# Moving one set of transposes ahead of a matmul unit in a feed-forward pipeline on Trainium2

## The chip, the cores and the metric

The kernel runs on one core of one Trainium2 chip. The metric is the device time of one execution in microseconds. The core has five instruction streams that meet only at semaphores: TensorE (PE in the profile, its weight loads PEld), VectorE (DVE), ScalarE (ACT), GpSimd (POOL) and SyncE (SP), which here issues most of the transfers.

## The reference

The program is a two-layer decoder trunk on 256 tokens of width 1024, in float32. Layer 0 is a retention mixer and a dense SwiGLU; layer 1 is a state-space mixer (S5) and a SwiGLU in which each token goes to 2 of 8 experts. The part that matters here is the SwiGLU, of width 3584, once dense and once for each expert:

```python
def _swiglu(h, w_gate, w_up, w_down):
    return (jax.nn.silu(h @ w_gate) * (h @ w_up)) @ w_down
```

## The kernel before

**Precision.** Each float32 product is made of three fp32r products: a weight is split into a high part (ScalarE copies it to `weights_hi`) and a low part (VectorE subtracts, `weights_lo`), an activation likewise, and TensorE adds hi x hi, hi x lo and lo x hi (`product3`).

**Units.** The weights come in units of 128 x 2048 values (1 MB). SyncE loads unit n into one of six buffers (`weights_raw`), ScalarE splits the high part, VectorE the low part, each into one of three buffers, and TensorE uses the unit and raises `used`. The split of unit n needs unit n - 3 used; the load of unit n needs the low split of unit n - 6 done. Each engine works through the units in their order, and what else it has to do stands at fixed places between them, by the unit's number.

**A feed-forward stage** (`ffn`, one on each engine with the same numbering) has seven steps (s = 0 to 6) of 512 columns of the width of 3584. Step s has two gate units, two up units and two down units. The down units of a step come a step later, so that their activations can be made ready meanwhile. The order of the 42 units is: step 0: gate 0, 1, up 2, 3; step 1: gate 4, 5, up 6, 7, down of step 0 8, 9; step 2: gate 10, 11, and so on; the down units of step 6 are 40, 41. In the dense stage there are two tiles of 128 tokens, in the stage of the experts one, with at most 128 rows gathered for the expert.

**Between them**, for step 0:
- ScalarE applies silu to the gate rows in PSUM after units 0 and 1, ahead of its split of unit 4 (line 832, into `silu_of_gate`).
- VectorE multiplies it with the up rows in PSUM into `act_rows`, ahead of its split of unit 6, when units 2 and 3 are used (lines 1088 to 1095). I call this the product of the gate and the up rows.
- TensorE transposes `act_rows` in four (dense: eight) 128 x 128 pieces (`turn`, `turn_rows`, line 1533) into the banks of the up rows.
- ScalarE copies these to `act_transposed_hi` ahead of its split of unit 7, and VectorE the rest to `act_transposed_lo`, behind its split of unit 6 and ahead of that of unit 7.
- The up units of step 1 wait for that (they write the same banks), and the down units of step 0 read it.

For the steps from 1 on, `turn(s)` stands between the two down units of the step before. The experts are expert 0, then a loop over experts 1 to 6, then expert 7. The wait of VectorE ahead of the product is, in its own `ffn`:

```python
if i in mult_at:
    s = s0 + mult_at[i]
    dve.wait_ge(silu_done, count(s + 1, e, STEPS))
    dve.wait_ge(used, count(u0 + ffn_first(mult_at[i]) + 4, e, FFN_UNITS))
```

where `mult_at` holds `ffn_first(s) + 6`, which is unit 6 for step 0, and the split of unit i follows behind it.

Of the kernel before, what the change touches and what calls it, by code (L numbers as in the profile page):

```python
# [120 lines left out]
def ffn_first(s):  # L121

    return 0 if s == 0 else 6 * s - 2
# [17 lines left out]
def trunk(nc, A, consts, out):  # L141
    with ExitStack() as ctx:
# [163 lines left out]
        def gate_banks(tts):  # L306
            return list(range(tts))

        def up_banks(tts):
            return list(range(tts, 2 * tts))  # L310
# [116 lines left out]
        def count(static, e=None, per=0):  # L427

            return static if e is None else e * per + static
# [1022 lines left out]
        def _(pe):  # L1452
# [12 lines left out]
            def rows_unit(n, half, banks, x_hi, x_lo, e=None, norm_i=None):  # L1465

                split_ready(n, e)
                hi = w_hi[:, n % SPLIT, :].rearrange("p (k n) -> p k n", k=4)
                lo = w_lo[:, n % SPLIT, :].rearrange("p (k n) -> p k n", k=4)
                for k in range(4):  # L1470
                    kt = 4 * half + k
                    x_ready(norm_i, kt)
                    for t, bank in enumerate(banks):
                        cols = slice(t * P, (t + 1) * P)
                        ins = product3(PS[:, bank, :], x_hi[:, kt, cols], x_lo[:, kt, cols], hi[:, k, :], lo[:, k, :],
                                       kt == 0, kt == KT - 1)
                ins.then_inc(used, 1)
# [17 lines left out]
            def out_unit(n, half, tts, a_hi, a_lo, first, last, e=None):  # L1495

                split_ready(n, e)
                hi = w_hi[:, n % SPLIT, :].rearrange("p (k n) -> p k n", k=2)
                lo = w_lo[:, n % SPLIT, :].rearrange("p (k n) -> p k n", k=2)
                for k in range(2):  # L1500
                    ft = 2 * half + k
                    for t in range(tts):
                        for dh in range(2):
                            c = slice(dh * 512, dh * 512 + 512)
                            ins = product3(PS[:, out_bank(t, dh), :], a_hi[:, t, ft, :], a_lo[:, t, ft, :],
                                           hi[:, k, c], lo[:, k, c], first and ft == 0, last and ft == FT - 1)
                ins.then_inc(used, 1)
# [21 lines left out]
            def turn_rows(banks):  # L1529

                for t, bank in enumerate(banks):
                    for ft in range(FT):
                        ins = nc.tensor.transpose(PS[:, bank, ft * P:(ft + 1) * P],  # L1533
                                                  act_rows[:, t, ft * P:(ft + 1) * P], ident)
                return ins

            def ffn(u0, s0, tts, x_hi, x_lo, e=None, after_up0=None, each=None, before_last=None):
                def turn(s):
                    pe.wait_ge(mult_done, count(s0 + s + 1, e, STEPS))
                    turn_rows(up_banks(tts)).then_inc(act_t_done, 1)  # L1540

                def down(s, half, i):
                    if half == 0:
                        pe.wait_ge(act_lo, count(s0 + s + 1, e, STEPS))
                    out_unit(u0 + i, half, tts, ht_hi[s % 2], ht_lo[s % 2], s == 0, s == STEPS - 1, e)

                for s in range(STEPS):
                    f0 = ffn_first(s)
                    if s0 + s:
                        pe.wait_ge(silu_done, count(s0 + s, e, STEPS))  # L1550
                    for half in range(2):
                        rows_unit(u0 + f0 + half, half, gate_banks(tts), x_hi, x_lo, e,
                                  1 if u0 == FFN_U0 and s == 0 else None)
                        if s == 1 and half == 0:
                            turn(0)
                    if s0 + s:
                        pe.wait_ge(act_lo, count(s0 + s, e, STEPS))
                    for half in range(2):
                        rows_unit(u0 + f0 + 2 + half, half, up_banks(tts), x_hi, x_lo, e)
                    if s == 0:  # L1560
                        if after_up0:
                            after_up0()
                        continue
                    down(s - 1, 0, f0 + 4)
                    turn(s)
                    if each:
                        each(s)
                    down(s - 1, 1, f0 + 5)
                if before_last:
                    before_last()  # L1570
                down(STEPS - 1, 0, FFN_UNITS - 2)
                down(STEPS - 1, 1, FFN_UNITS - 1)
# [57 lines left out]

            norm(1)
            ffn(FFN_U0, 0, TT, xt_hi, xt_lo)


# [124 lines left out]
            def experts(p):  # L1759
# [6 lines left out]
                def expert(e, last):  # L1766
                    pe.wait_ge(xg_lo_ready, count(EXPERTS * p + 1, e, 1))

                    def after_up0():
                        if p or not isinstance(e, int) or e > 0:  # L1770
                            pe.wait_ge(y0_copied, count(EXPERTS * p, e, 1))
                            pe.wait_ge(y1_copied, count(EXPERTS * p, e, 1))

                    def each(s):
                        if s == 2 and last and p == 0:
                            pe.wait_ge(pick_g_ready, 1)
                            for t in range(TT):
                                ins = nc.tensor.transpose(PS[:, 6, t * P:(t + 1) * P], pick_g[:, t, :], ident)
                            ins.then_inc(put_t_done, 1)

                    def before_last():
                        if not last:
                            turn_slots(p, e + 1)

                    ffn(u0, STEPS * (1 + EXPERTS * p), 1, xg_hi, xg_lo, e, after_up0, each, before_last)
# [37 lines left out]
```

## Time and profile before

| | |
|---|---|
| Time, median of 3 runs | 1689.72 us (1688.13 to 1692.17) |
| Time of the profiled execution | 1692.17 us |
| Span of the profiled execution | 1690.4 us |
| TensorE busy | 1591.4 us, 94% |
| VectorE busy | 1237.0 us, 73% |
| ScalarE busy | 978.8 us, 58% |
| GpSimd busy | 185.8 us, 11% |
| Read from HBM | 460.70 MB, 282 GB/s over the span |
| Mean granted TensorE clock | 0.975 of 2.4 GHz |

The span goes from the first to the last instruction; the time also has what lies around it. TensorE's matmuls are pipelined and their ends are modelled: the start of one and the start of the next tell its pace, and the idle time in brackets is counted from a modelled end. The dense stage lies from 243 to 500 us or so, the S5 mixer behind it, and the stage of the experts from 695 to 1672 us.

### The profile page before, as it was taken

The numbers are of one execution on the slowest core, as the hardware profiler recorded it, in microseconds if no ns is written. First come the engines' busy times: TensorE is split into PE (matmuls) and PEld (weight loads), VectorE is DVE, ScalarE is ACT, GpSimd is POOL, SyncE is SP. The second block draws the span as 40 slices with busy tenths as digits, with TensorE's granted clock in tenths as the row PEclk, the third lists the DMA queues.
The fourth block names the chain that finished last, engine by engine and source line by source line (L and its number), as shares of the span: only waits on it lengthen the run. The fifth ranks groups of instructions, "written<-read, shape, count | busy, mean of one in ns | idle before, by whom it ended". The sixth has DMA issues, their size and how long they took to land.

```text
span 1690.4 us, 19561 instructions
## 1 busy us (share of the span) xinstructions
PE 1591.4 (94%) x7522; PEld 1288.6 (76%) x7522; DVE 1237.0 (73%) x851; ACT 978.8 (58%) x716; POOL 185.8 (11%) x179
## 2 busy tenths in 40 slices
PE   5999979999987777899999999999999999999996
PEld 5888868888875466788888888888888888888884
DVE  4555454444447975688888888888888888888895
ACT  4444443433445124477777777777777777777773
POOL 4499300000015200000000000000000000000100
PEclk9999989999999888799999999999999999999998
DMA  9554637755531035779999999999999999999992
GB/s 286 170 175 150 200 112 262 278 194 174 190 121 50 1 113 168 260 293 363 359 389 361 370 378 365 362 379 361 372 380 349 380 379 351 376 383 351 397 390 93
DMA packets 201966, 468.38 MB, mean 277 GB/s; under 512 B 7752, under 2 KB 20256, under 8 KB 201904
## 3 DMA queue, kind: packets, MB, share of 16 engines
q1 hardware_dynamic: 199728, 460.39, 75.8%
q0 software_dynamic: 1888, 6.36, 1.2%
q8 instruction: 40, 0.66, 0.2%
q10 hardware_dynamic: 288, 0.80, 0.1%
q14 instruction: 22, 0.18, 0.0%
HBM read 460.70 MB, written 15.21 MB: 282 GB/s over the span
## 4 chain that ended last, share of the span: by engine, by line
PE 62%; DVE 3%; issue 0%; ACT 0%; DVEq 0%; ACTq 0%
PE PS L1454 60%; PE PS L1533 1%; DVE scan L1051 0%; PE PS L1746 0%; DVE states L1051 0%; DVE scan_tmp L1051 0%; PE PS L1516 0%; DVE residual L1051 0%; DVE scan L1256 0%; DVE normed_rows L1310 0%; DVE normed_rows L1064 0%; DVE share_tmp L1373 0%; DVE normed_rows L1447 0%; DVE gathered_lo L1051 0%; DVE normed_transposed L1314 0%
## 5 line engine op out<-in xcount | busy, mean ns | idle before, releaser
L1051 DVE TENSOR_TENSOR weights_lo<-weights_raw,weights_hi 128x2048 fp32r<-128x2048 f32 x418 | 961.8, 2304 | 333.7 <-ACT weights_hi L769 330.8
L769 ACT ACTIVATE weights_hi<-weights_raw 128x2048 fp32r<-128x2048 f32 x418 | 800.7, 1916 | 375.7 <-PE PS L1454 365.9
L1454 PE MATMUL PS<-weights_hi,gathered_hi 128*128 128x512 f32 x896 | 356.7, 398 | 2.4 <-DVE gathered_lo L1051 2.4
L1454 PE MATMUL PS<-weights_lo,gathered_hi 128*128 128x512 f32 x896 | 355.8, 397 | 0.0
L1454 PE MATMUL PS<-weights_hi,gathered_lo 128*128 128x512 f32 x896 | 355.5, 397 | 0.0
L1454 PE MATMUL PS<-weights_hi,act_transposed_hi 128*128 128x512 f32 x624 | 254.6, 408 | 3.4 <-DVE act_transposed_lo L1151 3.4
L1454 PE MATMUL PS<-weights_hi,act_transposed_lo 128*128 128x512 f32 x624 | 247.9, 397 | 0.0
L1454 PE MATMUL PS<-weights_lo,act_transposed_hi 128*128 128x512 f32 x624 | 247.5, 397 | 0.0
L1454 PEld LDWEIGHTS PS<-weights_hi,gathered_hi 128*128 128x128 f32 x896 | 169.1, 189 | 43.7 <-DVE gathered_lo L1051 2.6
L1454 PEld LDWEIGHTS PS<-weights_hi,gathered_lo 128*128 128x128 f32 x896 | 169.1, 189 | 41.3
L1454 PEld LDWEIGHTS PS<-weights_lo,gathered_hi 128*128 128x128 f32 x896 | 169.2, 189 | 40.6
L1454 PE MATMUL PS<-weights_hi,x_transposed_hi 128*128 128x512 f32 x416 | 165.5, 398 | 0.3 <-DVE x_transposed_lo L1079 0.3
L1454 PE MATMUL PS<-weights_lo,x_transposed_hi 128*128 128x512 f32 x416 | 165.1, 397 | 0.0
L1454 PE MATMUL PS<-weights_hi,x_transposed_lo 128*128 128x512 f32 x416 | 165.0, 397 | 0.0
L1454 PEld LDWEIGHTS PS<-weights_hi,act_transposed_hi 128*128 128x128 f32 x624 | 117.9, 189 | 30.0 <-DVE act_transposed_lo L1151 3.6
L1454 PEld LDWEIGHTS PS<-weights_hi,act_transposed_lo 128*128 128x128 f32 x624 | 117.7, 189 | 28.6
L1454 PEld LDWEIGHTS PS<-weights_lo,act_transposed_hi 128*128 128x128 f32 x624 | 118.2, 189 | 26.3 <-issue 0.7
L745 POOL DMA_INDIRECT row_back<-results_by_slot,pair_index x4 | 7.5, 1873 | 837.4 <-DMA results_by_slot<-expert_rows 836.5
L1454 PEld LDWEIGHTS PS<-weights_hi,x_transposed_hi 128*128 128x128 f32 x416 | 78.5, 189 | 19.7 <-issue 0.9
L1454 PEld LDWEIGHTS PS<-weights_hi,x_transposed_lo 128*128 128x128 f32 x416 | 78.5, 189 | 19.2
L1454 PEld LDWEIGHTS PS<-weights_lo,x_transposed_hi 128*128 128x128 f32 x416 | 78.5, 189 | 18.8
L832 ACT ACTIVATE silu_of_gate<-PS 128x512 f32<-128x512 f32 (+1 forms) x63 | 40.8, 647 | 67.7 <-PE PS L1454 67.7
(269 smaller groups left out, 1231.0 us busy)
## 6 DMA issues: line engine op xcount, KB each, us to landing
weights_raw<-in_moe_w_up SPq DMA_DIRECT2D x111, 1024.0 KB, 6.4
weights_raw<-in_moe_w_down SPq DMA_DIRECT2D x111, 1024.0 KB, 6.5
weights_raw<-in_moe_w_gate SPq DMA_DIRECT2D x110, 1024.0 KB, 6.7
weights_raw<-in_ret_w_in SPq DMA_DIRECT2D x24, 1024.0 KB, 5.4
weights_raw<-in_ffn_w_gate SPq DMA_DIRECT2D x14, 1024.0 KB, 5.1
weights_raw<-in_ffn_w_up SPq DMA_DIRECT2D x14, 1024.0 KB, 5.1
weights_raw<-in_ffn_w_down SPq DMA_DIRECT2D x14, 1024.0 KB, 5.0
weights_raw<-in_ret_w_out SPq DMA_DIRECT2D x8, 1024.0 KB, 4.9
```

Source lines behind the costliest of these rows:

```text
L745: pool.indirect_dma_start(back[t][j][:, :], None, from_slots[p], bass.IndirectOffsetOnAxis(ap=pair_i[:, 1 + p, j, t:t + 1], axis=0)).then_ ...
L769: return nc.scalar.activation(o, i, ACT.Copy)
L832: nc.scalar.activation(gated[:, 0:tts, :], PS[:, 0:tts, :], ACT.Silu).then_inc(silu_done, 1)
L1051: return nc.vector.tensor_tensor(o, a, b, op)
L1454: return nc.tensor.matmul(o, l, r, start=start, stop=stop)
L1533: ins = nc.tensor.transpose(PS[:, bank, ft * P:(ft + 1) * P], act_rows[:, t, ft * P:(ft + 1) * P], ident)
```

## The change

In TensorE's `ffn`, the transposes of step 0 (`turn(0)`) move from behind the first gate unit of step 1 (unit 4) to behind the last up unit of step 0 (unit 3), ahead of unit 4. They are the same instructions with the same wait for `mult_done`. The function is used by the dense stage and by every expert, so the move applies nine times in a run. The other engines' programs are not touched.

```diff
                     for half in range(2):
                         rows_unit(u0 + f0 + half, half, gate_banks(tts), x_hi, x_lo, e,
                                   1 if u0 == FFN_U0 and s == 0 else None)
-                        if s == 1 and half == 0:
-                            turn(0)
                     if s0 + s:
                         pe.wait_ge(act_lo, count(s0 + s, e, STEPS))
                     for half in range(2):
...
                     if s == 0:
                         if after_up0:
                             after_up0()
+                        turn(0)
                         continue
                     down(s - 1, 0, f0 + 4)
                     turn(s)
```

`after_up0` waits, from expert 1 on, until the result rows of the expert before are copied from their banks.

## Rows read from the trace of the kernel before

**Rows 1.** Busy time of a stretch: length, five engines, clock, DMA share, GB/s.

```profile
705.00:1671.00 966.00, 966.00 (x4276) 779.55 (x4276) 839.74 (x464) 699.27 (x458) 8.07 (x5) 1.00 0.98 361
```

**Rows 2.** What TensorE waited for, whole run: us, times, longest.

```profile
PE PS L1516 <- ACT normed_rows L808: 22.2, 3, 11.1
```

**Rows 3.** Groups by line, 705 to 1655 us.

```profile
L769 ACT ACTIVATE weights_hi<-weights_raw 128x2048 fp32r<-128x2048 f32 x324 | 620.9, 1917 | 183.0 <-PE PS L1454 180.1 <-DMA weights_raw<-in_moe_w_up 1.5 <-DMA weights_raw<-in_moe_w_gate 0.8
...
L1051 DVE TENSOR_TENSOR act_rows<-silu_of_gate,PS 128x512 f32<-128x512 f32 x55 | 37.4, 680 | 0.0
```

**Rows 4.** Timeline of TensorE, experts 1 and 7: start, us, engine, line, op.

```profile
829.84 0.40 PE L1454 MATMUL PS<-weights_hi,gathered_hi 128*128 128x512 f32 x1
...
832.65 0.60 PE L1533 MATMUL PS<-constants,act_rows 128*128 128x128 f32 x4
833.01 0.48 PE L1454 MATMUL PS<-weights_hi,gathered_hi 128*128 128x512 f32 x1
...
1564.52 0.60 PE L1533 MATMUL PS<-constants,act_rows 128*128 128x128 f32 x4
```

**Rows 5.** Timeline of VectorE, experts 1 and 7.

```profile
826.93 4.54 DVE L1051 TENSOR_TENSOR weights_lo<-weights_raw,weights_hi 128x2048 fp32r<-128x2048 f32 x2 [1.04 <-ACT weights_hi L769]
831.39 0.68 DVE L1051 TENSOR_TENSOR act_rows<-silu_of_gate,PS 128x512 f32<-128x512 f32 x1
831.99 2.29 DVE L1051 TENSOR_TENSOR weights_lo<-weights_raw,weights_hi 128x2048 fp32r<-128x2048 f32 x1
...
1563.32 0.68 DVE L1051 TENSOR_TENSOR act_rows<-silu_of_gate,PS 128x512 f32<-128x512 f32 x1
```

**Rows 6.** Timeline of ScalarE, expert 1.

```profile
827.23 1.92 ACT L769 ACTIVATE weights_hi<-weights_raw 128x2048 fp32r<-128x2048 f32 x1 [0.32 <-PE PS L1454]
...
833.29 0.60 ACT L769 ACTIVATE act_transposed_hi<-PS 128x512 fp32r<-128x512 f32 x1 [1.33 <-PE PS L1533]
833.78 1.91 ACT L769 ACTIVATE weights_hi<-weights_raw 128x2048 fp32r<-128x2048 f32 x1
```

**Rows 7.** Timeline at the first gathered rows, ahead of expert 0.

```profile
693.80 1.22 DVE L1051 TENSOR_TENSOR gathered_lo<-PS,gathered_hi 128x1024 fp32r<-128x1024 f32 x1 [1.20 <-issue]
695.08 0.79 PE L1454 MATMUL PS<-weights_hi,gathered_hi 128*128 128x512 f32 x1 [2.44 <-DVE gathered_lo L1051]
```

**Rows 8.** Timeline of TensorE and VectorE, expert 0.

```profile
707.88 0.40 PE L1454 MATMUL PS<-weights_hi,gathered_hi 128*128 128x512 f32 x1
...
709.77 0.68 DVE L1051 TENSOR_TENSOR act_rows<-silu_of_gate,PS 128x512 f32<-128x512 f32 x1
710.68 0.60 PE L1533 MATMUL PS<-constants,act_rows 128*128 128x128 f32 x4
```

**Rows 9.** Timeline of TensorE and VectorE, dense stage.

```profile
266.28 0.39 PE L1454 MATMUL PS<-weights_hi,x_transposed_hi 128*128 128x512 f32 x1
...
266.55 1.22 DVE L1051 TENSOR_TENSOR act_rows<-silu_of_gate,PS 128x1024 f32<-128x1024 f32 x1 [1.39 <-PE PS L1454]
...
271.90 1.03 PE L1533 MATMUL PS<-constants,act_rows 128*128 128x128 f32 x8
```

**Rows 10.** Timeline of TensorE at the end of the retention stage.

```profile
220.80 0.80 PE L1454 MATMUL PS<-weights_hi,act_transposed_hi 128*128 128x512 f32 x1 [3.35 <-DVE act_transposed_lo L1151]
221.39 0.63 PE L1454 MATMUL PS<-weights_lo,act_transposed_hi 128*128 128x512 f32 x1
221.82 0.63 PE L1454 MATMUL PS<-weights_hi,act_transposed_lo 128*128 128x512 f32 x1
```

**Rows 11.** Busy time of TensorE, clock and DMA in slices.

```profile
220.00:221.00 1.00, 0.20 (x1) 0.73 0.85 264
221.00:222.00 1.00, 1.00 (x3) 0.50 1.05 408
...
223.00:224.00 1.00, 1.00 (x4) 0.56 0.00 0
251.00:252.00 1.00, 1.00 (x6) 1.00 1.02 422
```

## The prediction, made before the changed kernel was run

> **What bounds the kernel now.** I read the busy time by stretch first. From 705 to 1671 us, which is the whole stage of the eight experts once its clock is up, TensorE is busy 966.00 us of 966.00, at a granted clock of 1.00 [rows 1]. So there TensorE has no idle time that a better order could take away, and every microsecond in which it is made to wait is added to the end. The reader is to see both halves of that: nothing to gain, everything to lose. The list of what TensorE waited for says the same from the other side: its largest entry is 22.2 us in three waits for normed rows [rows 2], which belong to the norms between the stages. The groups by line show how the other engines stand in that stage. The split on ScalarE waited 180.1 us for TensorE's matmuls, and for weights that had not landed 1.5 + 0.8 us in 324 splits [rows 3]. The weights are there in time, and the two splitting engines follow TensorE, not the other way round.
>
> Next I read the timeline of TensorE, VectorE and ScalarE at the place of the change, in expert 1, the first turn of the loop. Unit 4 (the first gate unit of step 1) starts at 829.84 and ends where the transposes start, at 832.65: 12 products in 2.81 us. The four transposes take 0.36 us until the next product at 833.01 [rows 4]. Counting back, unit 3 (the last up unit of step 0) ends at 829.84 and unit 2 at 829.84 - 2.81 = 827.03.
>
> VectorE does the low splits of units 4 and 5 from 826.93 to 831.47, and only then the product of the gate and the up rows, from 831.39 to 832.07 [rows 5]. Its code asks for this product only after the split of unit 5. ScalarE starts the high split of unit 5 at 827.23, which is 0.20 us after unit 2 gave its buffer free, and ends it at 829.15 [rows 6]; VectorE's split of unit 5 then takes 2.29. So VectorE is busy with unit 5 until 831.47 in any case, 1.63 us beyond the end of unit 3.
>
> **The change part by part.** No instruction is added or removed. The transposes of step 0's activations (`turn(0)`, four for each expert and eight in the dense stage) go from behind unit 4 to ahead of unit 4. They take the same 0.36 us there, so the move by itself costs nothing. What moves with them is the wait for the product, on TensorE's in-order queue. It stood behind 2.81 us of matmuls that do not need it; now units 4 and 5, which do not need it either, are queued behind it. No DMA is issued in the moved part and no DMA queue is passed.
>
> *The seven experts from 1 to 7.* Nothing ahead of the product changes: splits 4 and 5 depend on units 1 and 2. The product ends at 832.07 as before. The wake of TensorE by a VectorE result is 0.06 us: an activation split from 693.80 for 1.22 us ends at 695.02 and TensorE starts at 695.08 [rows 7]. The transposes start at 832.07 + 0.07 = 832.14 in place of unit 4's start at 829.84: 2.30 us are lost. The last expert has the same picture (product at 1563.32, transposes at 1564.52 [rows 4, 5]), and its unit 3 ended at 1564.52 - 2.81 = 1561.71, product's end 1564.00, so 2.36. I take 2.30 for each: 7 x 2.30 = 16.1 us.
>
> *Expert 0.* Unit 4 starts at 707.88, the product runs from 709.77 to 710.45 [rows 8]. 710.45 + 0.07 - 707.88 = 2.64 us.
>
> *The dense stage.* Here a unit has 24 products and lasts 5.62 us, so both splits of unit 5 are long done. The product starts at 266.55, 0.27 us after unit 4 started at 266.28, and has twice the size, 1.22 us [rows 9]. 266.55 + 1.22 + 0.07 - 266.28 = 1.56 us.
>
> *Starting again after a wait.* The first product after a wait takes longer than those behind it; after the 3.35 us wait the next one starts 0.59 us later, the following ones 0.43 [rows 10]. That was at half clock; at full clock I estimate 0.1 us, halfway between nothing and those 0.16. Nine times 0.1 is 0.9 us.
>
> *What the delay does behind it.* Unit 5 starts 2.3 us later, at 832.14 + 0.36 + 2.81 = 835.31, and gives the buffer of unit 7 free (unit 4's) then. High split 0.20 + 1.92, low split 2.29 and 0.05 between them: unit 7 is split at 839.8. TensorE needs it at 835.31 + 2 x 2.81 = 840.9. There is 1.1 us left, the same as in the steady steps. The activations are turned at 832.5, so ScalarE's copy, now 833.29 [rows 6], runs 0.1 us earlier or so, and nothing in the other steps comes later than TensorE itself. The copy being early frees nobody, for TensorE was not waiting for it. I cost this at nothing; if that 1.1 us were gone, each microsecond lacking would be paid eight times. The loads have even more room: SyncE issues a unit's load when the low split six units back is done, and a wait of TensorE delays both ends alike.
>
> Sum: 16.1 + 2.64 + 1.56 + 0.9 = 21.2 us. The profiled execution took 1692.17 us (span 1690.4), the slowest of the three shown, so it would take 1713.4. The median is 1689.72, 2.45 lower, so the median after is 1710.9; I say 1711.
>
> **The rivals.**
>
> A, as above: 1711 us.
>
> B, on the other side: the stage is bound by its weight transfers, and TensorE makes up for its wait from units that are already landed. For it speaks that the DMA engines are busy 0.98 of the stage at 361 GB/s [rows 1]. Against it: in such a stage TensorE would be seen waiting for splits, and the splits for landings, and they waited 2.3 us in all; and single stretches reach 422 GB/s [rows 11], so 361 is not the ceiling. It would decide only if a unit's load took over 2.81 us of transfer; a unit's 128 x 2048 values are 1.05 MB, which at 422 GB/s take 2.49. Even then TensorE could not work faster than the 2.81 us that it works at now. The time would be 1690. The Trainium skill, DMA: Bandwidth & Descriptors, section Specifications, gives a limit of about 358 GB/s for the HBM share of one core; by that rule this stage would stand at its memory limit and the wait would be absorbed. The trace disagrees with its 422 GB/s here.
>
> C: the waits make the clock fall. After the one wait of 3.35 us at full clock, the granted clock went to 0.73 in the slice where the wait ended, then 0.50, and 0.56 in the slice from 223 [rows 10, 11]: about 3.1 us at 1.2 GHz in place of 2.4, in which 3 products start per microsecond and not 6, so some 1.5 us are lost. Eight waits with it would add 8 x 1.5 = 12 us: 1723. The new waits are 2.3 to 2.6 us, shorter than the shortest with which the trace shows a fall, and matmuls are packed on both sides. No row shows what a wait of 2.3 us at full clock does, so it isn't excluded. [...]
>
> D: the wait is only as long as the product itself, because VectorE comes to it when unit 3 ends. Then each expert loses by the dense stage's form, with the product's mean of 0.68 us [rows 3]: 0.27 + 0.68 + 0.07 = 1.02, plus 0.1 to start again. 8 x 1.12 + 1.66 = 10.6 us, 1700. Against it stands that the split of unit 5 cannot start before ScalarE's is done at 829.15, and both depend only on unit 2.
>
> E: the delay doesn't end with one wait: unit 7 or 8 comes late because ScalarE's and VectorE's queues now meet their work in bunches. Their spare room is 1.1 us (unit 7) and, with the 0.6 us of the silu ahead of the split of unit 8, about 0.6 there. If 1 us per expert were lost over it: +8 us, 1719.
>
> **How the numbers follow.** A 0.80, B 0.04, C 0.05, D 0.04, E 0.07. A's own range is 1707 to 1715: the wake and the restart may be nothing (-1.5) or twice (+1.5), and three runs spread over 4 us. The range of 8 in 10 takes in part of D's and E's sides: 1705 to 1719. About 0.2% of the time, 3.4 us, is what can be told from no change; only B lies within it, or by a hair faster. Faster 0.01, same 0.03, slower 0.96.
>
> **What would show it.** In the list of waits, TensorE has a new entry, of its transposes (L1533) for `act_rows`, nine times, in all some 19 us (the profile counts idle from the modelled end of a product, 0.1 to 0.2 us behind its successor's usual start), longest 2.6. The product on VectorE stands where it stood, relative to the start of its expert. The expert's period is 2.3 us longer, and TensorE has no other new wait. The clock stays 1.00 in the stage: a fall would show C. A wait for `weights_lo` behind the new one would show E, a new wait near 1 us D, and an unchanged period B. The prediction is wrong if TensorE's other times change at all, since the whole argument is that they don't.

## The result, and the profile after

The changed kernel takes 1717.15 us (1716.13 to 1718.23, 4 runs) against 1689.67 before: 27.5 us slower, ratio 1.0162, 95% interval 1.0146 to 1.0177. The forecast was 1711, with a range of 1705 to 1719. The direction and the waits came out, but 1717.15 lies outside the 1707 to 1715 that the prediction gave its likeliest case. What is lacking is a part of rival C, the fall of the clock, which was given 0.05: it came behind some of the waits and not behind all. The profiled execution after took 1722.45 us (span 1720.6), 5 us over the median of the four others; a part of that is seen below.

First the stage of the experts in one row (columns as in [rows 1]):

```profile
705.00:1700.00 995.00, 977.51 (x4278) 786.41 (x4277) 840.22 (x465) 701.70 (x459) 6.48 (x5) 0.99 0.96 351
```

TensorE is now busy 977.51 of 995.00 us where it had no gap at all [rows 1], and the clock's mean reads 0.99. The 17.5 us of idle time, with 1.4 of the dense stage, are one entry in the list of TensorE's waits over the whole run:

```profile
PE PS L1516 <- ACT normed_rows L808: 22.5, 3, 11.3
PE PS L1454 <- POOL states L726: 20.2, 3, 9.0
PE PS L1533 <- DVE act_rows L1051: 18.9, 9, 2.5
PE PS L1454 <- DVE states L1051: 11.7, 1, 11.7
```

The entry for `act_rows` is new: nine waits, 18.9 us. The others moved by 0.4 us at most: the first one stood at 22.2 [rows 2], the two for `states` at 20.4 and 11.8. The splits of ScalarE still wait for TensorE and not for weights (as [rows 3]):

```profile
L769 ACT ACTIVATE weights_hi<-weights_raw 128x2048 fp32r<-128x2048 f32 x324 | 621.0, 1917 | 208.7 <-PE PS L1454 208.7
```

Then expert 0, TensorE and VectorE together, which answers to [rows 8]:

```profile
709.21 0.39 PE L1454 MATMUL PS<-weights_hi,gathered_lo 128*128 128x512 f32 x1
...
711.35 0.68 DVE L1051 TENSOR_TENSOR act_rows<-silu_of_gate,PS 128x512 f32<-128x512 f32 x1
...
712.08 0.66 PE L1533 MATMUL PS<-constants,act_rows 128*128 128x128 f32 x4 [2.48 <-DVE act_rows L1051]
...
712.50 0.48 PE L1454 MATMUL PS<-weights_hi,gathered_hi 128*128 128x512 f32 x1
```

Unit 3's last product starts at 709.21, so the unit ends one product (0.23 us) later, at 709.44. The product of gate and up rows runs from 711.35 to 712.03, the transposes start at 712.08: 2.64 us, to the hundredth what was worked out. The first product of unit 4 comes 0.42 us after them where it was 0.35, the price of starting again.

For the loop, here is VectorE's product in experts 1, 2, 5, 6 and 7, with the transposes of expert 1, as [rows 4, 5]:

```profile
835.67 0.68 DVE L1051 TENSOR_TENSOR act_rows<-silu_of_gate,PS 128x512 f32<-128x512 f32 x1
...
836.41 1.08 PE L1533 MATMUL PS<-constants,act_rows 128*128 128x128 f32 x4 [2.12 <-DVE act_rows L1051]
...
961.57 0.68 DVE L1051 TENSOR_TENSOR act_rows<-silu_of_gate,PS 128x512 f32<-128x512 f32 x1
...
1339.16 0.68 DVE L1051 TENSOR_TENSOR act_rows<-silu_of_gate,PS 128x512 f32<-128x512 f32 x1
...
1463.49 0.68 DVE L1051 TENSOR_TENSOR act_rows<-silu_of_gate,PS 128x512 f32<-128x512 f32 x1
...
1589.41 0.68 DVE L1051 TENSOR_TENSOR act_rows<-silu_of_gate,PS 128x512 f32<-128x512 f32 x1
```

From one product to the next is the length of one turn. Before, it was (1563.32 - 831.39) / 6 = 121.99 us. After, it is 961.57 - 835.67 = 125.90 for expert 1, 1589.41 - 1463.49 = 125.92 for expert 6, but 1463.49 - 1339.16 = 124.33 for expert 5. So there are two kinds of turn: one is 2.34 us longer than before, which is the wait, and the other 3.9. The idle time in brackets is 2.12 us in each of the experts 1 to 6. What differs is the clock. TensorE in slices of 1 us around the wait of expert 1 (length, busy time, PEclk, DMA share, GB/s):

```profile
835.00:836.00 1.00, 0.00 (x0) 1.00 0.93 311
836.00:837.00 1.00, 0.59 (x3) 0.74 0.97 387
837.00:838.00 1.00, 1.00 (x5) 0.50 1.04 412
...
839.00:840.00 1.00, 1.00 (x4) 0.55 1.07 416
840.00:841.00 1.00, 1.00 (x6) 1.00 1.03 395
```

The clock falls as the wait ends (0.74 in the slice from 836), stays at 0.50, and comes back at the end of the slice from 839, 3.4 us later. While it is down, the products start 0.43 us apart, where it is 0.23 at full clock (12 in 2.81 us [rows 4]):

```profile
838.14 0.63 PE L1454 MATMUL PS<-weights_hi,gathered_lo 128*128 128x512 f32 x1
838.56 0.63 PE L1454 MATMUL PS<-weights_hi,gathered_hi 128*128 128x512 f32 x1
```

And the slices in which the clock fell in experts 2, 3, 4, 6 and 7, with one behind the wait of expert 5 for comparison:

```profile
962.00:963.00 1.00, 0.69 (x5) 0.89 0.99 399
1089.00:1090.00 1.00, 1.00 (x4) 0.54 1.03 406
1215.00:1216.00 1.00, 1.00 (x5) 0.68 1.03 401
1341.00:1342.00 1.00, 1.00 (x6) 1.00 1.02 401
1464.00:1465.00 1.00, 0.78 (x5) 0.77 0.97 383
1590.00:1591.00 1.00, 0.76 (x5) 0.92 1.03 414
```

Expert 5 shows 1.00 there and in every slice around, and so does expert 0. The five turns with a fall have a mean of 125.88, so a fall costs 125.88 - 124.33 = 1.55 us. Six of eight experts pay for it, two don't. The sum for this execution: 7 x 2.34 + 2.7 (expert 0) + 1.6 (dense) + 6 x 1.55 = 30.0 us, against 1720.6 - 1690.4 = 30.2 measured.

### The profile page after: what moved, and what is told of

Same layout as the page of the kernel before. It is cut to its first block, busy times and chain, and to the rows that moved or that the text cites. A ratio compares the mean times of both kernels' runs of the same rounds, so it can differ in the third digit from the quotient of the medians.

```text
span 1720.6 us, 19561 instructions
## 1 busy us (share of the span) xinstructions
PE 1602.8 (93%) x7522; PEld 1295.1 (75%) x7522; DVE 1236.7 (72%) x851; ACT 979.7 (57%) x716; POOL 183.9 (11%) x179
## 4 chain that ended last, share of the span: by engine, by line
PE 62%; DVE 3%; issue 1%; ACT 0%; DVEq 0%; ACTq 0%
PE PS L1454 59%; PE PS L1533 2%; DVE scan L1051 0%; PE PS L1745 0%; DVE act_rows L1051 0%; DVE states L1051 0%; DVE scan_tmp L1051 0%; PE PS L1516 0%; DVE scan L1256 0%; DVE residual L1051 0%; DVE weights_lo L1051 0%; DVE normed_rows L1310 0%; DVE normed_rows L1064 0%; ACT weights_hi L769 0%; DVE normed_rows L1447 0%
## 5 line engine op out<-in xcount | busy, mean ns | idle before, releaser
L1454 PE MATMUL PS<-weights_hi,gathered_hi 128*128 128x512 f32 x896 | 360.4, 402 | 2.4 <-DVE gathered_lo L1051 2.4
L1454 PE MATMUL PS<-weights_lo,gathered_hi 128*128 128x512 f32 x896 | 359.5, 401 | 0.0
```

The costliest lines, as they stand in the source:

```text
L1454: return nc.tensor.matmul(o, l, r, start=start, stop=stop)
```

## The experiments

Two theories. Theory 1: the surplus is the waits (about 21 us) and the falls of the clock behind some of them (1.5 us each). Theory 2: it is the wait and what comes late behind it, such as splits that meet in bunches, whatever the clock does. The kernels of one group ran on one chip beside the kernel before (first four experiments: 1690.20 us, 17 runs; the others: 1690.33, 15 runs). An edit is shown against the changed kernel, unless the text says that it is against the kernel before.

**The changed kernel again.** No edit.

> The changed kernel once more, on the chip of the three runs beside it. Both theories: about 27.5 us over the kernel before (1717). Theory 1 (waits and clock) holds that this is 20 to 21 us of waits of TensorE plus some 1.5 us for each fall of the clock behind a wait; the number of falls may differ between executions (6 of 8 in the profile after), so its profile should show between 3 and 8 falls, and a span that goes with them at 1.5 us each. Theory 2 (the wait's own length plus late splits behind it, whatever the clock does) expects the same surplus for every expert.

1718.40 us (1715.93 to 1723.43, 5 runs), ratio 1.0168 (1.0153 to 1.0182). The span of its profile is 1716.5, and the clock fell behind 5 of 8 waits, not quite the same ones as the first time (in expert 5 now, not in 3 and 7). The turns are 125.8 to 125.9 us with a fall and 124.33 in the one loop turn without. The first product of the experts' stage stands here:

```profile
708.98 0.68 DVE L1051 TENSOR_TENSOR act_rows<-silu_of_gate,PS 128x512 f32<-128x512 f32 x1
```

In the first profile of this same kernel it stood at 711.35, and in the kernel before at 709.77 [rows 8]: what lies ahead of the experts differs by 2.4 us between two executions of one kernel. So the sum is taken from this product to the end of the span: 7 x 2.34 + 2.7 + 5 x 1.55 = 26.8 us, against (1716.5 - 708.98) - (1690.4 - 709.77) = 26.9 measured.

**A filler in the wait.**

```diff
                     if s == 0:
                         if after_up0:
                             after_up0()
+                        if tts == 1:
+                            for _ in range(8):
+                                mm(PS[:, 7, :], x_hi[:, 0, :], x_hi[:, 0:4, :].rearrange("p k c -> p (k c)"), True, True)
                         turn(0)
```

> The changed kernel, with eight more products of 128x512 ahead of turn(0) in each expert, into a PSUM bank that nobody reads in this stage, so that TensorE works through 1.9 of the 2.3 to 2.6 us in which it would wait. The wait for the product stays where it is. Theory 1: the clock never falls in the stage of the experts, and the time is that of the kernel before plus the waits alone, 20 to 21 us: 1710 to 1711, 6 to 7 us faster than the changed kernel. Theory 2: the filler changes nothing, 1717.

1711.19 us (1708.03 to 1714.04, 4 runs), ratio 1.0115 (1.0100 to 1.0129): 7.2 us faster than the changed kernel beside it, though TensorE does 64 products more. Its waits inside the experts' stage, and the clock at the place where it fell in expert 1:

```profile
PE PS L1533 <- DVE act_rows L1051: 2.6, 8, 0.6
```

```profile
835.00:836.00 1.00, 1.00 (x6) 1.00 0.94 262
...
837.00:838.00 1.00, 0.73 (x6) 1.00 0.99 379
838.00:839.00 1.00, 1.00 (x7) 1.00 1.04 408
839.00:840.00 1.00, 1.00 (x6) 1.00 1.05 412
```

The idle time is down from 17.5 to 2.6 us, and the clock stays at 1.00 in all eight experts. Every turn of the loop is now 124.3 us, the length of the changed kernel's turn without a fall. The wait for the product is thus as long as it was, and the 7.2 us are the clock's (4 or 5 falls at 1.55 us). Theory 2 falls.

**The product earlier on VectorE.**

```diff
-                mult_at = {ffn_first(s) + 6: s for s in range(STEPS)}
+                mult_at = {5 if s == 0 else ffn_first(s) + 6: s for s in range(STEPS)}
```

> The changed kernel, with VectorE's product of step 0 ahead of its split of unit 5 in place of unit 6. It then can start 0.2 us after unit 3 and TensorE waits for 1.0 to 1.1 us in each expert, not 2.3. Both: 8 x 1.1 + 1.6 = 10.4 us over the kernel before, 1700, if the clock stays up in so short a wait. Theory 1: no fall of the clock, so 1700. If short waits make it fall as well: up to 12 us more. Theory 2 with late splits: unit 5's low split ends at 3.2 us after unit 3's end where it ended at 1.6, so that TensorE may wait again ahead of unit 5 or 6, 1 us or more for each expert: 1708.

1700.41 us (1698.05 to 1703.63, 5 runs), ratio 1.0059 (1.0046 to 1.0071). Expert 1, VectorE and TensorE:

```profile
830.83 0.69 DVE L1051 TENSOR_TENSOR act_rows<-silu_of_gate,PS 128x512 f32<-128x512 f32 x1 [0.97 <-PE PS L1454]
...
831.57 0.66 PE L1533 MATMUL PS<-constants,act_rows 128*128 128x128 f32 x4 [0.94 <-DVE act_rows L1051]
```

The idle time in brackets is 0.94 us where it was 2.12. The turns are 123.13 us, 1.14 more than before, where rival D's sum had 1.12. There is no fall and no second wait: unit 5's split has room for being 1.6 us later. So of the 28.2 us of the changed kernel in this group, 10.2 are what waiting for the product itself costs, another 10.8 (1711.19 - 1700.41) were VectorE's split of unit 5 standing ahead of it in the queue, and the last 7.2 are the clock.

**The dense stage alone** (against the kernel before).

```diff
-                        if s == 1 and half == 0:
+                        if s == 1 and half == 0 and tts == 1:
+                            turn(0)
...
+                        if tts == 2:
+                            turn(0)
                         continue
```

> Half of the change: turn(0) early in the dense stage alone, behind unit 4 in the experts as before. Both theories: 1.56 us for the wait of VectorE's product, 1691.3, at the edge of what can be measured; the experts' stage keeps its 966 us without a wait. If the time rose by over 4 us, something other than the nine waits would be at work.

1691.98 us (1688.9 to 1695.46, 12 runs), ratio 1.0013 (1.0004 to 1.0021): 1.8 us, forecast 1.56. Without a wait in the experts there is no fall of the clock there.

**Partly into unit 4.** To vary the wait alone, `turn(0)` was put inside unit 4, behind one or two of its four groups of products (against the kernel before, whose call behind unit 4 is gone).

```diff
                 for k in range(4):
                     kt = 4 * half + k
+                    if between and k == 1:
+                        between()
                     x_ready(norm_i, kt)
```

(k == 2 in the second kernel; `between` is `turn(0)` for unit 4 of a stage.)

> The kernel before with turn(0) inside unit 4, behind the first of its four groups of three products (dense: six), in place of behind all four or ahead of all. The wait is then 2.30 - 0.70 = 1.6 us in experts 1 to 7, 1.94 in expert 0, 0.16 in the dense stage. Theory 1: 7 x 1.6 + 1.94 + 0.2 = 13.3 us plus some 0.9 for starting again, if the clock stays up: 1704. If waits of 1.6 us bring it down too, 1.5 us more for each fall, up to 1716. Theory 2: as much per microsecond of wait as the full move, 27.5 x 13.3 / 20.3 = 18 us, 1708.

1703.53 us (1702.04 to 1706.40, 5 runs), ratio 1.0076 (1.0063 to 1.0090). TensorE's waits for `act_rows` in the whole run:

```profile
PE PS L1535 <- DVE act_rows L1051: 11.8, 8, 1.8
```

The turns are 123.62 us, 1.63 longer than before (forecast 1.6), all alike, and there is no fall.

> The same behind the second of the four groups: the wait is 2.30 - 1.40 = 0.9 us in experts 1 to 7, 1.24 in expert 0, none in the dense stage. Theory 1: 7 x 0.9 + 1.24 = 7.5 us plus some 0.8 for starting again, no fall of the clock: 1698. Theory 2: 27.5 x 7.5 / 20.3 = 10 us, 1700.

1700.19 us (1697.46 to 1700.51, 5 runs), ratio 1.0055 (1.0042 to 1.0069).

```profile
PE PS L1535 <- DVE act_rows L1051: 6.2, 8, 1.1
```

Its turns are 122.92 us, 0.93 more than before, as forecast, with no fall. The median is 9.9 us over before, which is theory 2's number (1700) and not theory 1's (1698). But theory 2 wants the surplus in the turns, 27.5 x 0.9 / 20.3 = 1.2 us in each, and they have 0.93. The profiled execution took 1697.46. It came to the experts' stage 2.9 us earlier than the kernel before did (709.77 [rows 8]):

```profile
706.89 0.68 DVE L1051 TENSOR_TENSOR act_rows<-silu_of_gate,PS 128x512 f32<-128x512 f32 x1
```

From there on it lost (1695.7 - 706.89) - (1690.4 - 709.77) = 8.2 us, where 7 x 0.93 and 1.3 for expert 0 make 7.8. The other four runs, without a profile, took 1700.2 to 1700.5. What set the profiled execution ahead of them wasn't followed.

**The product later.**

```diff
-                mult_at = {ffn_first(s) + 6: s for s in range(STEPS)}
+                mult_at = {7 if s == 0 else ffn_first(s) + 6: s for s in range(STEPS)}
```

> The changed kernel with VectorE's product of step 0 behind its split of unit 6 as well (ahead of that of unit 7). The wait grows by about one low split: experts 1 to 7 to 2.30 + 2.9 = 5.2 us (split of unit 6 ends about 834.3 where unit 3 ended at 829.84), expert 0 to 5.5, dense to about 4. Theory 1: 7 x 5.0 + 5.3 + 4 = 44 us of waits, and the clock falls behind every one of the eight, and in the dense stage too: 9 x 1.5 = 13 us, together 57, 1747. Without the clock's part (theory 2 with its late splits at the same 7 us): 1741.

1762.85 us (1758.44 to 1763.93, 5 runs), ratio 1.0418 (1.0404 to 1.0432): 72.5 us slower, not 57, and over both theories' numbers (1747 and 1741). Expert 1, and then the clock around it:

```profile
850.34 0.68 DVE L1051 TENSOR_TENSOR act_rows<-silu_of_gate,PS 128x512 f32<-128x512 f32 x1
...
851.08 1.11 PE L1533 MATMUL PS<-constants,act_rows 128*128 128x128 f32 x4 [4.93 <-DVE act_rows L1051]
```

```profile
849.00:850.00 1.00, 0.00 (x0) 1.00 1.03 410
850.00:851.00 1.00, 0.00 (x0) 0.54 1.02 401
851.00:852.00 1.00, 0.92 (x5) 0.50 1.06 408
...
855.00:856.00 1.00, 1.00 (x4) 0.50 1.06 389
856.00:857.00 1.00, 1.00 (x4) 0.54 0.93 342
```

The clock fell behind each of the eight waits, as forecast. But it fell in the middle of the wait, at about 850.1, and came back at 856.9, after 6.8 us and not 3.4, and so in every expert. The turns are 129.72 us: 7.73 more than before, of which 5.15 are the wait with the start behind it (4.93 idle, and the 0.22 by which 2.34 was over the 2.12 in brackets) and 2.58 the clock. My expectation had 1.5 for the clock. The dense stage's wait was 5.5 us and not 4, and its clock fell too. Over nine waits that is about 47 us of waiting (expected 44) and 23 of the clock (expected 13), together 70, against 1761.0 - 1690.4 = 70.6 by the spans. What was mis-sized is the price of a fall, which is not the same behind a longer wait.

**The old waits filled.** The same filler in the kernel before, at three waits that it has anyway: 12 products behind the last `turn_y`, and 22 each ahead of `norm(1)` and `norm(2)`.

```diff
+            def keep_busy(n):
+                for _ in range(n):
+                    mm(PS[:, 0, :], xt_hi[:, 0, 0:P], xt_hi[:, 0:2, :].rearrange("p k c -> p (k c)"), True, True)
...
             turn_y(HEADS - 1)
+            keep_busy(12)
...
+            keep_busy(22)
             norm(1)
...
+            keep_busy(22)
             norm(2)
```

> The kernel before, with the lesson turned round: products that nobody reads fill TensorE's old waits ahead of the first two norms inside the trunk (22 of 128x512, 5.2 of 5.6 us, each) and behind the last transposes of the retention mixer (12, 2.8 of 3.35 us). Theory 1: the clock does not fall there, where it ran at 1.2 GHz for 3 to 5 us each time: 1.5 us are gained at the retention mixer's end and 1 to 2 at each norm, of which the copies of the transposed rows may hide some: 3 to 5 us, 1686. If it is the same as before, a fall of the clock costs nothing where other engines set the pace.

1689.12 us (1686.03 to 1690.38, 11 runs) against 1690.33 (15 runs), ratio 0.9990 (0.9981 to 0.9999). That is the fastest of all kernels here, by 1.2 us, which is hardly more than its uncertainty. The clock did what was asked of it. First the slices of 1 us behind two of the old waits in the kernel before, then those of the filled kernel behind all three:

```profile
240.00:241.00 1.00, 1.00 (x7) 0.50 0.00 0
495.00:496.00 1.00, 1.00 (x6) 0.50 0.00 0
```

```profile
220.00:221.00 1.00, 1.00 (x6) 1.00 1.06 403
240.00:241.00 1.00, 0.95 (x4) 1.00 0.00 0
495.00:496.00 1.00, 1.00 (x11) 1.00 0.00 0
```

And the transposes of the first of these norms, before and with the filler:

```profile
239.26 3.65 PE L1516 MATMUL PS<-constants,normed_rows 128*128 128x128 f32 x16 [5.58 <-ACT normed_rows L808]
243.19 0.77 PE L1454 MATMUL PS<-weights_hi,x_transposed_hi 128*128 128x512 f32 x1 [0.29 <-DVE x_transposed_lo L1079]
```

```profile
236.58 1.94 PE L1516 MATMUL PS<-constants,normed_rows 128*128 128x128 f32 x16 [0.58 <-ACT normed_rows L808]
240.05 0.47 PE L1454 MATMUL PS<-weights_hi,x_transposed_hi 128*128 128x512 f32 x1 [1.53 <-DVE x_transposed_lo L1079]
```

They now take 1.94 us, 1.71 less, but 1.53 us of waiting for the low parts of the rows follow where 0.29 did before: 1.24 of the 1.71 us go into a longer wait for VectorE. The profile of this kernel has a span of 1684.2 us, 6 us under that of before, but that pair flatters it: it is the fastest of its own runs beside the slowest of the first four of the other's. By the medians the expected 3 to 5 us did not come; where the rest went wasn't followed further.

## Why the prediction was right, and where it missed

- *TensorE sets the pace in the stage and a wait is added whole.* Right. The ScalarE row and the turns show it: four kernels with waits of different length (2.30, 1.1, 1.6 and 0.9 us worked out) have, without a fall of the clock, turns that are longer than before by that length, to 0.05 us (2.34, 1.14, 1.63, 0.93).
- *The product stays where it is, because splits 4 and 5 stand ahead of it.* Right. early_product takes split 5 from in front of it, and 1.2 us per turn are gone.
- *2.30, 2.64 and 1.56 us.* The first is 2.34 with the start behind it, the second 2.64, the third measured 1.8 by itself at an uncertainty of its own size. The sum of waits and restarts, forecast as 21.2, is 21.0 in the filler kernel, where the clock has no part.
- *Nine waits, some 19 us in the list, longest 2.6.* 18.9, nine times, longest 2.5.
- *No bunching behind it (E), no help from landed weights (B), not as short as the product (D).* Right; no other wait appeared. The slices behind the waits move up to 416 GB/s, and nothing was absorbed. The Trainium skill, DMA: Bandwidth & Descriptors, section Specifications, has about 358 GB/s for a core as its half of what a stack of HBM gives to two; here, with one core at work, that was no limit, as the 416 GB/s show.
- *The clock stays at 1.00 (C given 0.05).* Wrong, and this is the step that failed. The prediction took the wait of 3.35 us [rows 10] as the shortest that brings a fall, and reasoned that 2.3 is below it. A single row at 3.35 says that 3.35 is enough, not that less isn't. And the trace of the kernel before had a shorter one, at a place of which the prediction uses the rows for something else: the first product on the gathered rows, at 695.08, stands behind a wait of 2.44 us and takes 0.79 us [rows 7]. TensorE in slices there, in the kernel before:

```profile
694.00:695.00 1.00, 0.00 (x0) 0.96 0.95 361
695.00:696.00 1.00, 0.92 (x2) 0.50 1.00 406
```

The clock fell at the end of that wait, which is as long as the new ones, though the work ahead of it was other (products of 128x128). In the changed kernel it fell behind 6 and 5 of 8 waits in two profiles, ten of these eleven with 2.1 us idle. By its own test ("wrong if TensorE's other times change at all") the argument missed here: products started 0.43 us apart where it had 0.23.
- *The price of a fall, 1.5 us.* Right: 1.55. The way to it was not: it reads the count in the rows as products that start in a microsecond, 3 and not 6, but the count takes in every product that overlaps the slice. Starts 0.43 and 0.23 us apart are 2.3 and 4.3 in a microsecond, which gives nearly the same ratio. At the medians, 27.5 - 21.0 leaves 6.5 us, 4 falls or so. The Trainium skill, TensorE: Matmul & The Clock Gate, section Why this matters for your kernels, advises against gaps between bursts of matmuls that are longer than the ones here; by it the new waits would have been safe. The measurement decides: 11 of 16 of them brought a fall, at 1.55 us each on top of a gap of 2.3.
- *The range, 1705 to 1719.* The result lies in it by luck. Its upper side was room for E's bunching, of which nothing came; the falls that filled it belong to C, whose 1723 was left outside.

What stays open is which of the waits bring a fall. It isn't the length alone: expert 0's wait is the longest (2.48 us idle) and brought none in either profile, and expert 5 was spared in one execution and not in the next. In the profile after, the fall comes at the end of the wait in expert 1, and later behind it in experts 2, 3 and 4 (the slices above fit 836.5, 962.8, 1089.1 and 1215.4, against transposes at 836.41, 962.31, 1088.17 and 1214.03); expert 5 has none, and in experts 6 and 7 it is close behind the wait again. That looks like something that is not in step with the kernel, but this was only read off, not tested. Nor is a threshold shown: no fall came behind the eight waits of 1.6 us (1.9 in expert 0), of 1.1 and of 0.9 in one profile each, and one came behind each of the eight of 5.2.

## What to carry to other kernels

On an engine that is busy without a gap, don't ask only whether an instruction is early enough for who reads it, but what stands between it and its own operand: here 2.8 us of independent matmuls covered a wait that costs 21 us in nine places once it is ahead of them. Add the clock to the price of any wait of TensorE of 2 us or more, as a chance and not as a yes or no: a row with a wait of that length and no fall doesn't rule one out, since expert 5's wait was spared in one execution and not in the next. Before you call a wait short enough, look at every wait of the trace that you have, with the clock around it. If such a wait can't be avoided, products into an unused bank during it hold the clock (7 us here), but the better cure was to move the producer ahead in its queue.

## What of the hardware was not expected

The clock fell behind waits of TensorE as short as 2.1 us of idle time in the profile, in 11 of 16 waits of two profiles, and then stayed at 1.2 GHz for 3.4 us each time; with waits of 4.9 us it stayed there for 6.8 us, of which the first microsecond lay in the wait, eight times of eight. Eight products that nobody reads, 1.9 us of work, in a wait of 2.3 us were enough that it didn't fall in the profile. A fall of 3.4 us costs 1.55 us where half of it would be 1.7; the difference was not followed.
